# Gate weights of branch B kept in four buffers for both halves of the rows, memory weights after them

### What does this kernel compute?

```python
def dsa_branch(b_q, b_k, b_v, b_z, i_q, i_k, i_w, positions, ...):
    ...
    def block(args):
        rel = jax.nn.relu(jnp.einsum('bthd,bsd->bths', iqb, ik) * (IDX_DIM ** -0.5))
        score = jnp.einsum('bth,bths->bts', iwb, rel)
        ...
        _, sel = lax.top_k(score, topk)
        ...
        p = jax.nn.softmax(logits, axis=-1)
        return jnp.einsum('btngs,btsnd->btngd', p, v_sel)
    out = lax.map(block, ...)
    return out * jax.nn.silu(b_z)

def memory_branch(m_q, m_z, mem, mem_norm_gain, w_mem_kv, ...):
    memn = rms_norm(mem, mem_norm_gain)
    kvm = (memn @ w_mem_kv).reshape(bsz, mem.shape[1], 2, M_HEADS, M_HEAD_DIM)
    km = rms_norm(kvm[:, :, 0], mem_k_norm_gain)
    vm = kvm[:, :, 1]
    ...

proj = rms_norm(x, norm_gain) @ w_in      # b_z: 1024 of the 14928 columns
```

### What was edited?

Before, the eight 256-column loads of `bz` weights are the four column groups, loaded once for the first 512 rows and a second time for the other 512, in turn with the eight loads of memory weights. After, the four column groups are loaded once; the first half of the rows is computed from them (units 0 to 7), then the second half, and each buffer takes a load of memory weights once its second pair of `bz` units is done. The loads of the first 32 units go from 16 to 12. The units are the same ones in another order:

- before: bz, km, bz, km, bz, vm, bz, vm, and so on, 32 units, loads in the order of use;
- after: bz x8 (loads 0 to 3), bz x2 (load 0), bz x2 (load 1), km x2 (load 4), bz x2 (load 2), vm x2 (load 5), bz x2 (load 3), km x2 (load 6), vm x2 (load 7), km x2 (8), vm x2 (9), km x2 (10), vm x2 (11). `units` holds the number of the load as its third value; load q waits for the last unit of load `fill_back(q)`.

```diff
     def fill_plan(self):
         halves = [("km", 0), ("vm", 0), ("km", 1), ("vm", 1), ("km", 2), ("vm", 2), ("km", 3), ("vm", 3)]
-        loads = [x for q in range(8) for x in (("bz", q), halves[q])]
-        units = []
-        for q in range(0, 16, 2):
-            for j in range(2):
-                units += [("bz", q + j, q), (halves[q // 2][0], 2 * halves[q // 2][1] + j, q + 1)]
+        loads = [("bz", q) for q in range(4)] + halves
+        units = [("bz", c, c // 2) for c in range(8)]
+        for q in range(9):
+            if q < 4:
+                units += [("bz", 8 + 2 * q + j, q) for j in range(2)]
+            if q >= 1:
+                kind, n = halves[q - 1]
+                units += [(kind, 2 * n + j, 3 + q) for j in range(2)]
         for kind, count in (("au", 4), ("az", 4), ("gate", 8)):
...
     def fill_slot(self, q):
-        return q % 4 if q < 16 else q % 2
+        return q % 4 if q < 12 else q % 2
 
     def fill_back(self, q):
-        return q - 4 if q < 18 else q - 2
+        return q - 4 if q < 14 else q - 2
...
-        col0 = {"bz": O_BZ, "km": 0, "vm": 1024, "au": O_AU, "az": O_AZ, "gate": O_GB}[kind] + (c % 4 if kind == "bz" else c) * 256
+        col0 = {"bz": O_BZ, "km": 0, "vm": 1024, "au": O_AU, "az": O_AZ, "gate": O_GB}[kind] + c * 256
```

### Where does the old version spend its time?

The page is one execution under the profiler, slowest core; times in us unless marked ns, Lnnn a source line. Parts: engine busy times, 40 slices in busy tenths (PEclk is TensorE's granted clock), DMA queues, the critical chain, the costliest instruction groups (busy, mean ns, idle before and its releaser), DMA issues.

```text
span 1712.9 us, 31328 instructions; the slowest of 8 cores (1694.1 to 1712.9 us)
## 1 busy us (share of the span) xinstructions
PE 1639.4 (96%) x10080; PEld 817.0 (48%) x10080; DVE 885.4 (52%) x1397; ACT 910.3 (53%) x1825; POOL 390.4 (23%) x526
## 2 busy tenths in 40 slices
PE   2899999998999999999999999999999999999999
PEld 1677744444443434435356554444444444444444
DVE  3788733358997795999999402234312111121111
ACT  3888633687888988888888554935110101101000
POOL 0244464511110122101001110136232222222100
PEclk8999999999999999999999999999999999999999
DMA  9655977699924334242220664173575355484682
GB/s 192 220 194 199 233 96 127 97 141 135 133 35 59 49 50 57 47 75 35 53 38 8 99 151 71 30 111 49 99 123 88 62 83 88 74 160 98 133 184 77
DMA packets 181612, 173.69 MB, mean 101 GB/s; under 512 B 24272, under 2 KB 166864, under 8 KB 176848
## 3 DMA queue, kind: packets, MB, share of 16 engines
q0 software_dynamic: 130416, 94.87, 40.4%
q1 hardware_dynamic: 46144, 67.36, 13.4%
q10 hardware_dynamic: 4896, 9.46, 1.6%
HBM read 248.17 MB, written 18.35 MB: 156 GB/s over the span
## 4 chain that ended last, share of the span: by engine, by line
PE 84%; DMA 6%; ACT 3%; DVE 3%; issue 3%; POOL 1%; DVEq 0%; ACTq 0%; POOLq 0%; SPq 0%
PE ps L371 47%; PE ps L1074 15%; PE ps L1163 5%; PE ps L1292 4%; PE ps L1276 4%; PE ps L1278 3%; PE ps L1181 2%; DMA wkv<-w_in 2%; DVE xs L604 1%; DMA wf<-w_mkv 1%; PE ps L458 1%; PE ps L1069 1%; DMA gate_rows<-zr 1%; DMA wbr<-w_m 1%; PE ps L1071 1%
## 5 line engine op out<-in xcount | busy, mean ns | idle before, releaser
L1252 DVE TENSOR_SCALAR_CACHE_REDUCE wsel<-S,bis 128x512 uint8<-128x512 f32 (+6 forms) x140 | 359.6, 2568 | 0.3 <-issue 0.3
L371 PE MATMUL ps<-hT,wl 128*128 128x512 bf16 x1536 | 346.1, 380 | 1.5 <-DVE accm L1891 1.0
L1195 ACT ACTIVATE relu<-ps 128x512 bf16<-128x512 f32 x576 | 297.8, 605 | 57.0 <-PE ps L1163 53.7
L1074 PE MATMUL ps<-hT,wf 128*128 128x512 bf16 x1280 | 302.5, 381 | 0.0
L371 PEld LDWEIGHTS ps<-hT,wl 128*128 128x128 bf16 x1536 | 150.3, 98 | 183.8 <-issue 5.2
L1864 ACT ACTIVATE sg<-ps 128x512 f32<-128x512 f32 x64 | 38.2, 597 | 331.0 <-PE ps L371 331.0
L1074 PEld LDWEIGHTS ps<-hT,wf 128*128 128x128 bf16 x1280 | 114.9, 98 | 171.6 <-issue 54.7
L1891 DVE TENSOR_TENSOR sg<-ps,sg 128x512 f32<-128x512 f32 x64 | 44.3, 692 | 280.9 <-PE ps L371 277.8
L1310 ACT ACTIVATE P<-ps 128x512 bf16<-128x512 f32 x288 | 161.9, 603 | 10.2 <-PE ps L1292 0.5
L1276 PE MATMUL ps<-qb,kT 128*128 128x512 bf16 x288 | 109.7, 381 | 8.4 <-ACT P L1310 7.2
L1292 PEld LDWEIGHTS ps<-Vt,P 128*128 128x128 bf16 x1152 | 87.1, 98 | 63.0 <-issue 4.4
(11 more groups left out here) (211 smaller groups left out, 2052.0 us busy)
## 6 DMA issues: line engine op xcount, KB each, us to landing
x<-xall SPq DMA_DIRECT2D x32, 1024.0 KB, 5.6
wl<-w_in POOLq DMA_DIRECT2D x14, 2048.0 KB, 19.5
wf<-w_in POOLq DMA_DIRECT2D x24, 1024.0 KB, 9.9
wq<-w_in POOLq DMA_DIRECT2D x4, 2048.0 KB, 25.6
wf<-w_mkv POOLq DMA_DIRECT2D x8, 1024.0 KB, 18.9
wl<-w_out POOLq DMA_DIRECT2D x4, 2048.0 KB, 18.3
xo<-xown SPq DMA_DIRECT2D x32, 256.0 KB, 7.5
y<-ot ACTq DMA_DIRECT2D x32, 256.0 KB, 3.8
```

Of the source, the lines that this page charges most:

```text
L371: i = e.matmul(self.bank(b)[:, 0:n], lhsT=lhs(k), rhs=rhs(k), start=(k == 0), stop=(k == kc - 1))
L1074: i = e.matmul(b, lhsT=w[:, k, wc:wc + 128], rhs=self.hT[:, k, hs], start=(k == 0), stop=(k == 15))
L1195: e.activation(out=self.relu_of(i, n)[:, sub, :], in_=self.bank(self.prod_bank(i, n, sub)), func=AF.Relu).then_inc(self.ACT.mark("relu", i ...
L1252: e.tensor_scalar(out=self.junk[self.pos(i)][:, 0:nk], in0=Sv, scalar1=mid, scalar2=0.5 - TOPK, op0=ALU.is_ge, op1=ALU.add, accum_out=cnt) ...
```

### How long did it take before?

| | us |
|---|---|
| time, median of the runs | 1711.95 |
| time of the profiled execution | 1714.47 |
| span of its slowest core (core 1) | 1712.9 |
| spans of the other seven cores | 1694.1 to 1711.3 |
| PE busy on core 1 | 1639.4 (96%) |
| ScalarE busy | 910.3 (53%) |
| VectorE busy | 885.4 (52%) |
| GpSimd busy | 390.4 (23%) |
| matmuls of the fill units on the first 32 units (16 bz, 8 km, 8 vm) | 335.5 to 475 |
| all 96 units | 335.5 to 971 |

### Faster or slower?

Slower: a run takes 0.66% more time than it did.

The changed kernel takes 1725.12 us, the median of its runs (1723.93 to 1730.77). Against the kernel before, in runs on the same chip, the ratio is 1.0066 with a 95% interval of 1.0043 to 1.0089: 0.66% slower, or 11.3 us on 1716 (1716.29 us is the median of all five runs of the kernel before, 1711.95 that of the first three). The profiled execution took 1723.93 us and its slowest core, now core 7, has a span of 1722.3 us.

What follows compares the result with a forecast made beforehand. TensorE was taken to bound the stretch of the units, busy 126.8 of 133 us, beside DMA engines never free. Terms -4 + 7.5 + 1 + 2 gave 6.5 us slower on 1712; less one, 1717 us, range 1708 to 1727.

Steps and rivals of the forecast that it cites:

- the late load: Load issued when the last bz unit is done: TensorE waits 4.5 to 9 us, 6 taken, plus 1.5 for lower clock.
- The first memory load: First load of memory weights, with two bz units or 10 us until its use and a quieter queue: about 1 us lost.
- The stores: Twelve km and vm units in a row: ScalarE waits for zr buffers behind 6.8 us stores, costing TensorE 2 us.
- The gain: In the fill units, a 2.4 us TensorE wait for a load and its clock, 1.7 us, go: about 4 us saved.
- Another us: Taken off the summed time of the whole kernel, since the slowest core may be another: one us.
- never free: In the 133 us stretch where the units run, DMA engines are always occupied; fourteen loads pass, 9.5 us each.

### Why the kernel became slower, and where the prediction was off

**The cause.** The changed kernel reads four loads less and is 0.66% slower (1.0043 to 1.0089), because it holds all four weight buffers until the gate weights (the `bz` units) are used for the second half of the rows. While it does, the DMA engines stand nearly idle: a share of 0.07 from 360 to 384 us, where it had been 1.33. After that, twelve units on memory weights (`km` and `vm`, the keys and values of the memory tokens) stand in a row and want a load and two stores every 5 us or so, where one load takes 12.3 us. With all memory loads left out (their units then multiply with the weights still in the buffers) and two more store buffers, in the same order of matmuls, the ratio to the kernel before was 0.996 (0.9946 to 0.9974). So loads and stores that come too close together are the loss, all but perhaps 2 us of it. The traces say the same: from the first of the 96 fill units to the last, the kernel before took 632.5 us, the changed one 647.4, and that run 632.0 (means of eight cores; 629.6 to 630.9 on the three cores of the kernel before that waited for no load). The saved reads were worth nothing, since the DMA time they freed lies where no buffer was free to receive a load. That it is the held buffers which bring the loads together is read from their times (the first load after the four of the start was issued at 384 us and not at 348); no run frees the buffers and keeps the order.

**How the loss divides.** With the late load, the one issued when the last bz unit is done, left out alone the ratio came down from 1.0066 to 1.0031 (6.0 us); with two more store buffers alone to 1.0035 (5.3 us); with both to 1.0009. The memory loads that are left then still held TensorE for 2.6 to 7.4 us on seven of the eight cores, and leaving them out too brought the ratio from 1.0009 to 0.996, 8 us (5 to 11, both on one chip). The first three differences compare runs that were set against different runs of the kernel before, so each is good to about 4 to 5 us either way.

**The late load: right.** The prediction said that this load has 5 us until its use, that TensorE waits 4.5 to 9 us, 6 taken, and loses 1.5 us by a lower clock. TensorE waited 5.1 to 8.5 us over the cores, and 6.0 us came back with the load left out (1 to 11), where 7.5 were put on it. On the slowest core the clock cost more than was said: it was 0.73 from 451 to 460 us, and with 8.71 us busy that is an estimated 2.4 us against 1.5.

**The first memory load: about right.** One us was given to it; it was late by 2.2 us on the slowest core, 1.2 us or less on the others.

**The stores: the term that was mis-sized.** The prediction had the mechanism, two stores in 5 us through two buffers that need 6.8 us each, and put only 2 us on it. Two more buffers brought back 5.3 us; the intervals leave 0.3 to 10, so the times alone would not rule 2 us out, but the trace gives the same size. On the slowest core of the changed kernel ScalarE waited 4.5 us for a km store of 9.19 us, TensorE waited 3.2 us behind that copy and 0.6 us behind another, and the clock was 0.83 over the 10 us around it, an estimated 1.2 us on 6.8 us of work: 5.0 us in all. The prediction put no clock on this wait. It also took the 6.8 us as if it were the time of every store. It is a median of a stretch where loads and stores share the DMA engines; with no loads about, and the same buffers and order, a km store took 1.9 us. The Trainium skill's page Trainium Kernel Development and Optimization, section Key Constraints, says that transfers issued from the different queues run on the same 16 DMA engines and interleave. The trace agrees: with the same buffers, stores from one queue slow down from 1.9 to 7.1 us under loads from another.

**The gain: it didn't come.** The prediction took off 4 us for the wait of 2.4 us and its clock in the kernel before. The wait was read on the slowest core of one execution, and half of the cores had no such wait, or one of 0.4 us. It did cost about that much where it was: the four cores of the kernel before that waited 1.3 to 3.0 us for loads took 633.0 to 636.0 us over the 96 units, the three without such a wait 629.6 to 630.9. (Of the 4 us, 1.7 were the clock, 0.19 of 9 us; TensorE had 6.57 us of work in them, which makes 1.2.) But the changed kernel put a like wait of its own in the same place (2.2 us for its first memory load, clock 0.89 from 390 to 405 us), so nothing was left of the gain; only the run without any memory load is faster than the kernel before. Another us was taken off because the slowest core may be another one, for which no row spoke.

**The step that wasn't taken.** The loads were weighed one at a time, each against its own slack, though the 9.5 us of a load in a full stretch (fourteen loads in 133 us of the kernel before) and the 5 us between memory loads both stood in the prediction. Put side by side they say that the whole run is too fast for the DMA engines. They were not quite as full as the prediction said ("never free"): from 438 to 447 us of that stretch their share was 0.13, so 9.5 us may be somewhat more than a load needs. Running the last bz units earlier, so that the late load had 10 us and not 5, showed the run's effect: the ratio stayed at 1.0059, TensorE waiting 4.0 us for the load and 5.0 us for copies to store buffers on the slowest core. With the store buffers added it was 1.0054, and the second and third load issued after it were late, the last of them after 23.20 us under way.

So the direction, slower by less than 2%, was right, and the size, 5 us, was less than half of the 11.3 us measured. Two terms failed: the stores, 2 us in the sum and 5.3 measured, and the gain, 4 us in the sum and none measured, with the 1 us for another slowest core. The late load, 7.5 in the sum and 6.0 measured, went a little the other way.

### What carries over to other kernels?

A weight buffer that is kept to save a reload is also a buffer that can't be loaded ahead. Count what the DMA engines do while it is held: here they stood nearly idle for 24 us, and the loads put off cost more than the four saved. When units with loads and units without are put in another order, compare the rate in the densest run (here a load per 5 us) with the rate of a full stretch (here one per 9.5 us), before the slack of any single load; curing one late load in such a run moves the wait to the next load or store. And count small stores in the same run: they share the engines with the loads, and a copy that waits for its buffer holds all that stands behind it on its engine.

### What was not expected of the hardware?

The weight loads made a 128 KB store take 7.1 us and not 1.9 us (medians of eight stores, same order of units and same store buffers).

A single gap of 7.9 us was followed by 9 us at a granted clock of 0.73, that is a mix of the two levels, 1.2 and 2.4 GHz, while TensorE had matmuls to do for 8.7 of them: 0.50 from 451 to 454 us, 0.70 to 457, 1.00 to 460. The Trainium skill's page TensorE: Matmul & The Clock Gate, in its Part 1 on the clock gate, says that the throttled state is the default and activity releases it. The trace agrees: the clock was 1.00 from 438 to 444 us, 0.61 in the gap from 444 to 451 us, and back at 1.00 from 457 us on.

The time of a load goes with what is under way beside it: the first memory load of the changed kernel, issued into idle DMA engines, took 9.0 us on core 0 and 12.2 us on core 7; one that had three others started within 12 us of it took 23.2 us.
